# Two chained transformer blocks on eight cores: the first loads in halves, three reads moved forward, two banks exchanged

## The chip, the cores and the metric

The kernel runs on all 8 cores of one Trainium2 chip, every core with the same program and its own 128 of the 1024 tokens to deliver. The metric is the device time of the slowest core, in microseconds, as the median of several runs. The kernel before takes 478.19 us (three runs, 477.79 to 478.51).

## The reference

Two blocks follow each other on a sequence of 1024 tokens with 1024 features. The first normalizes the tokens, projects them, and mixes three branches: window means over past tokens, a stick-breaking attention with 8 heads, and an attention to 256 memory rows. The second applies a short convolution mixer and then a sliding-window attention with a sink. Cut to what the change touches:

```python
h = rmsnorm(x, norm_g[l])
proj = jnp.einsum('bsd,de->bse', h, w_in[l])
(pool_v, pool_gate, sb_q, sb_k, sb_v, sb_gate, mem_q, mem_gate) = jnp.split(proj, split_points, axis=-1)
y_pool = pool_mixer(pool_v, pool_w[l], pool_scale[l]) * jax.nn.silu(pool_gate)
y_sb = stick_breaking_attention(heads(sb_q), heads(sb_k), heads(sb_v))      # per block of 128 queries:
#   z = q @ k * scale; log_a = log_sigmoid(z) + cum[-1] - cum; a = exp(log_a); out = a @ v
y_mem = memory_attention(mem_q, mem_k, mem_v, q_norm_g, k_norm_g)            # softmax over 256 rows
x = x + jnp.concatenate([y_pool, y_sb * silu(sb_gate), y_mem * silu(mem_gate)], -1) @ w_out[l]
...
x = x + short_conv_mixer(x, ...)
q, z = jnp.split(rmsnorm_2(x, ln_g) @ w_in, 2, axis=-1)                     # sliding window block
o = softmax_with_sink(rope(rmsnorm_2(q)), k_band) @ v_band
x = x + (o * jax.nn.silu(z)) @ w_out
```

All values are float32. A product that has to be exact is done as three matmuls: the operands are split into a rounded high part and the remainder, and high times high, high times low and low times high are added up.

## The kernel before, in words

Features lie on the 128 partitions, tokens along the rows. The 1024 features are 8 chunks of 128 (`KC`). Everything is written out by hand in the order of each engine; engines wait for each other by semaphores.

**The value stage** comes first. It projects the values of all 1024 tokens: for every chunk `k` of features and each of three parts (high tokens with high weights, low tokens with high weights, high tokens with low weights) there are 6 matmuls of 512 columns, one for each of the first 6 blocks `j` of 128 tokens (`value_steps`, line 2044), so 18 in a chunk. The last two blocks follow alone. SyncE issues the loads in one queue: the small vectors, then token chunk 0 (`tokens(0)`, 128 x 1024, line 392), the weights of chunks 0 and 1 (`value_weights(0)`, four loads of 128 x 256, line 397), token chunk 1, the weights of chunks 2 and 3, and so on. ScalarE copies each token chunk scaled into the high part (`tokens_hi`, line 756), each pair of weight chunks (`value_weights_hi`, line 752) and squares the tokens (line 762). VectorE makes the low parts (`tokens_lo`, line 1278; `value_weights_lo`, line 1273). TensorE waits in each chunk for the high parts, then the low tokens, then the low weights.

**The units.** After it, 16 units `u` run the stick-breaking attention, one for each pair of heads, query block and half of the keys. In each unit TensorE transposes the products (`turn`, line 1718), computes the scores of the next unit (`scores`, line 1702) and adds the values (`attend`, line 1732); ScalarE applies the sigmoid (`betas`, line 638) and the rounded copy of the transposed products (`weights_hi`, line 645); VectorE makes their remainder (`weights_low`, line 1113) and the running products of the next unit (`products`, a scan, line 1106). All other work of the first block is placed beside these steps: each engine has a function `beside(u, at)` that says what it does at place `at` of unit `u`. In units 10 to 12 this is: the attention gates (`gate_read`, line 1082, which takes a projection out of a bank), the memory scores (`memory_scores`, line 1834), their maxima on VectorE (`memory_max`, line 1239), their exponentials on ScalarE (`memory_exp`, line 738, behind a load of the function table), the transposed probabilities (`memory_turn`, line 1846), the two tokens ahead of the core's own (called halo: `halo_hi` line 672, `halo_lo` line 1168, `halo_sum` line 1174, `halo_out` line 1183) and the inputs of the window means (`pool_read`, line 1082). On ScalarE `output_low` (line 652) stands at the head of each even unit.

**Banks.** PSUM has 8 banks. The table `USES` lists, in order, every use of a bank and its number; a use waits until the one before it on the same bank is read (`open_bank`).

**The end.** The sliding-window block multiplies the core's own 128 tokens with weights in pairs of blocks (`own_pair`, line 2139): queries `bq0` to `bq3`, gates `bz0` to `bz3`, and the output. ScalarE takes each gate pair out of its bank (`gate_read` of ScalarE, line 964). Between the gates stand transposes of the queries (`query_turn`, use `qr1`, line 2158) and of the probabilities (`band_turn`, line 2197).

Of the kernel before, what the change touches and what calls it, by code (L numbers as in the profile page):

```python
# [5 lines left out]
F32 = mybir.dt.float32  # L6
# [77 lines left out]
for _n, _b in enumerate(IN_ORDER):  # L84
# [108 lines left out]
def build(nc, xT, memT, wall, poolw, consts, vecs, gainq, cnt, win, rope, ropeq, out):  # L193
    ctx = ExitStack()
    with ctx:
# [172 lines left out]
        def _(sy):  # L368
# [21 lines left out]

            def tokens(k):
                sy.dma_start(xin[:, k, :], xT[:, k, :]).then_inc(sig(f"x_in{k}"), 16)
# [18 lines left out]

            sy.dma_start(vec[:, :], vecs).then_inc(sig("vec_in"), 16)
            tokens(0)
            value_weights(0)
            tokens(1)
            value_weights(1)
            tokens(2)
# [204 lines left out]
        def _(sc):  # L622
# [125 lines left out]
            def value_weights_hi(q):  # L748

                ks = slice(2 * q, 2 * q + 2)  # L750
                sc.wait_ge(sig(f"v_in{q}"), 16 * PAIRS)
                sc.activation(values[0][:, :, ks, :], values[2][:, :, ks, :], ACT.Copy).then_inc(sig("wv_hi"), 1)  # L752

            def tokens_hi(k):
# [26 lines left out]
            sc.preload_act_table_set("natural_log_exp_and_others")  # L781
            sc.wait_ge(sig("vec_in"), 16)
            for k in range(KC):
                tokens_hi(k)
                if k == 0:
                    value_weights_hi(0)
                tokens_square(k)
                if k % 2 and k < KC - 1:
                    value_weights_hi(k // 2 + 1)
# [24 lines left out]
            def beside(u, at):  # L814
# [252 lines left out]
        def _(ve):  # L1067
# [80 lines left out]
            def gate_read(use, c):  # L1148
                scaled(ybuf[:, c, :], use, rbc[:, T0:], W)
# [120 lines left out]
            def value_weights_lo(q):  # L1270
                ks = slice(2 * q, 2 * q + 2)
                ve.wait_ge(sig("wv_hi"), q + 1)
# [3 lines left out]
            def tokens_lo(k):  # L1276
                ve.wait_ge(sig("xh_hi"), k + 1)
                ve.scalar_tensor_tensor(xl[:, k, :], xin[:, k, :], vec[:, V_G1 + k:V_G1 + k + 1], xh.bitcast(F32)[:, k, :],
                                        ALU.mult, ALU.subtract).then_inc(sig("xh_lo"), 1)

# [21 lines left out]
            ve.wait_ge(sig("vec_in"), 16)  # L1302
            for k in range(KC):
                tokens_lo(k)
                if k == 0:
                    value_weights_lo(0)
                else:
                    tokens_sum(k)
                if k % 2 and k < KC - 1:
                    value_weights_lo(k // 2 + 1)  # L1310
# [39 lines left out]
            def beside(u, at):  # L1350
                if (u, at) == (0, 3):
                    key_read(1, 1)
# [15 lines left out]
                if (u, at) == (5, 3):  # L1368
                    query_read(2)
# [10 lines left out]
                if (u, at) == (8, 2):  # L1380
                    key_read(3, 1)
                if (u, at) == (8, 3):
# [4 lines left out]
                if (u, at) == (9, 3):  # L1387
# [11 lines left out]
                if (u, at) == (11, 3):  # L1399
# [6 lines left out]
                if (u, at) == (12, 3):  # L1406
                    halo_out()
                    memory_max(2)
# [11 lines left out]
                if (u, at) == (14, 2):  # L1420
                    gate_read("sg3", 5)
                if (u, at) == (14, 3):
# [4 lines left out]
                if (u, at) == (15, 3):  # L1427
                    gate_read("pg1", 1)
                    memory_out(3)
# [4 lines left out]
            for u in range(UNITS):  # L1434
                beside(u, 0)
                weights_low(u, 0)
                if u and u % 2 == 0:
                    output_sum(u // 2 - 1)
                beside(u, 1)
                if u + 1 < UNITS:  # L1440
                    products(u + 1, (0,))
                beside(u, 2)
                weights_low(u, 1)
                if u + 1 < UNITS:
                    products(u + 1, (1,))
                beside(u, 3)
            output_sum(UNITS // 2 - 1)
# [204 lines left out]
        def _(pe):  # L1652
# [393 lines left out]
            for k in range(KC):  # L2046
                for part in range(3):
                    if part == 0:
                        pe.wait_ge(sig("wv_hi"), k // 2 + 1)
                        pe.wait_ge(sig("xh_hi"), k + 1)  # L2050
                    else:
                        pe.wait_ge(*((sig("xh_lo"), k + 1) if part == 1 else (sig("wv_lo"), k // 2 + 1)))
# [300 lines left out]
```

## Time and profile before

| | |
|---|---|
| runs, median (lowest to highest) | 478.19 us (477.79 to 478.51) |
| the profiled execution | 477.67 us |
| its span on the slowest core, core 2 | 475.9 us (others 472.6 to 475.2) |
| TensorE busy | 453.5 us, 95% of the span |
| ScalarE, VectorE, GpSimd busy | 219.8, 211.8 and 182.6 us |
| granted TensorE clock, core by core | 1.0, 0.993, 1.0, 1.0, 0.993, 0.996, 0.992, 0.996 |
| first matmul of core 2 | 12.3 us after the start |

The span runs from the first to the last instruction of a core; the rest of the execution's time lies around it. A busy TensorE need not be at its peak. The lists of waits say for how long an engine stood idle before a line and whose result ended that.

### The profile page before, as it was taken

What the parts mean: (1) busy time and instruction counts of PE and PEld (TensorE: products, weight loads), DVE (VectorE), ACT (ScalarE), POOL (GpSimd) and SP (SyncE); (2) the same over time, 40 slices, a digit from 0 to 9 for tenths busy, and PEclk for the clock granted to TensorE, in tenths of its full rate; (3) what the DMA queues carried; (4) which work ended last, traced back from release to release, by engine and by line L of the source; (5) the groups of instructions that cost most, each with busy time, mean ns of one, the idle gap of its engine ahead of it and who ended that gap; (6) DMA issues with size and microseconds to landing.
All of it is one profiled execution on the core that took longest, in us unless ns stands there. A gap on an engine that the chain in (4) does not pass through costs nothing.

```text
span 475.9 us, 7168 instructions; the slowest of 8 cores (472.6 to 475.9 us)
## 1 busy us (share of the span) xinstructions
PE 453.5 (95%) x2806; PEld 393.4 (83%) x2806; DVE 211.8 (44%) x395; ACT 219.8 (46%) x394; POOL 182.6 (38%) x114
## 2 busy tenths in 40 slices
PE   0999999999999999889999999999999999998997
PEld 0788878877788778668898899999999998787785
DVE  1994354445554466457633434333333221634322
ACT  2970563633425645678321555444444742335600
POOL 0003023303324105576810529998888720011300
DMA  7970444132023022210833655555555699960001
GB/s 144 294 240 0 131 158 155 49 129 90 0 69 110 0 90 95 79 55 9 259 114 85 201 177 176 179 178 179 180 186 193 181 301 339 340 251 12 1 0 46
DMA packets 21882, 65.13 MB, mean 137 GB/s; under 512 B 3164, under 2 KB 6876, under 8 KB 21848
## 3 DMA queue, kind: packets, MB, share of 16 engines
q1 hardware_dynamic: 21848, 64.67, 42.7%
q8 instruction: 23, 0.38, 0.3%
q14 instruction: 11, 0.09, 0.1%
HBM read 62.04 MB, written 0.52 MB: 131 GB/s over the span
## 4 chain that ended last, share of the span: by engine, by line
PE 89%; DVE 4%; ACT 3%; DMA 2%; issue 1%; SPq 0%; DVEq 0%; ACTq 0%
PE ps L1674 14%; PE ps L1675 14%; PE ps L1676 14%; PE ps L2044 10%; PE ps L2139 8%; PE ps L1903 6%; PE ps L1881 3%; PE ps L1702 3%; PE ps L1732 3%; PE ps L1718 2%; DMA weights_in_a<-in_w 2%; PE ps L2124 1%; PE ps L2208 1%; PE ps L1686 1%; PE ps L1753 1%
## 5 line engine op out<-in xcount | busy, mean ns | idle before, releaser
L478 POOL TENSOR_TENSOR weights_a<-weights_in_a,weights_a 128x1024 fp32r<-128x1024 f32 x44 | 105.0, 2397 | 123.4 <-ACT weights_a L626 123.1
L1675 PE MATMUL ps<-xl,weights_a 128*128 128x258 f32 (+3 forms) x376 | 111.7, 297 | 0.0
L1675 PEld LDWEIGHTS ps<-xl,weights_a 128*128 128x128 f32 x376 | 71.2, 189 | 1.5
L1674 PE MATMUL ps<-xh,weights_a 128*128 128x258 f32 (+3 forms) x200 | 64.2, 321 | 0.9 <-DVE h_split L1168 0.9
L1676 PE MATMUL ps<-xh,weights_a 128*128 128x258 f32 (+3 forms) x200 | 61.9, 309 | 0.0
L626 ACT ACTIVATE weights_a<-weights_in_a 128x1024 fp32r<-128x1024 f32 x44 | 46.1, 1055 | 30.1 <-DMA weights_in_a<-in_w 30.1
L1674 PE MATMUL ps<-xl,weights_a 128*128 128x258 f32 (+1 forms) x176 | 50.0, 284 | 0.0
L1676 PE MATMUL ps<-xl,weights_a 128*128 128x258 f32 (+1 forms) x176 | 49.5, 281 | 0.0
L1113 DVE TENSOR_TENSOR split_a<-ps,split_a 128x512 fp32r<-128x512 f32 (+1 forms) x32 | 21.0, 656 | 59.0 <-ACT split_a L645 59.0
L2044 PE MATMUL ps<-weights_a,xh 128*128 128x512 f32 x128 | 34.9, 404 | 12.3 <-ACT weights_a L752 12.3
L1674 PEld LDWEIGHTS ps<-xh,weights_a 128*128 128x128 f32 x200 | 37.7, 188 | 8.1 <-issue 6.7
L2044 PEld LDWEIGHTS ps<-weights_a,xh 128*128 128x128 f32 x128 | 25.0, 196 | 17.6 <-ACT weights_a L752 12.3
L1676 PEld LDWEIGHTS ps<-xh,weights_a 128*128 128x128 f32 x200 | 37.6, 188 | 2.1
L645 ACT ACTIVATE split_a<-ps 128x512 fp32r<-128x512 f32 (+1 forms) x32 | 18.3, 572 | 39.2 <-PE ps L1718 39.0
L478 POOL TENSOR_TENSOR weights_b<-weights_in_b,weights_b 128x1024 fp32r<-128x1024 f32 x14 | 33.5, 2402 | 5.5 <-ACT weights_b L626 5.5
L1676 PEld LDWEIGHTS ps<-xl,weights_a 128*128 128x128 f32 x176 | 33.6, 191 | 0.0
L1674 PEld LDWEIGHTS ps<-xl,weights_a 128*128 128x128 f32 x176 | 33.2, 189 | 0.0
L1675 PE MATMUL ps<-xl,weights_b 128*128 128x256 f32 (+1 forms) x112 | 31.6, 282 | 0.0
L549 POOL TENSOR_TENSOR st<-st,sm 128x1024 f32<-128x1024 f32 x4 | 7.6, 1895 | 59.8 <-DVE sm L1607 59.8
L1674 PE MATMUL ps<-xl,weights_b 128*128 128x256 f32 (+1 forms) x80 | 22.8, 285 | 0.0
L1676 PE MATMUL ps<-xl,weights_b 128*128 128x256 f32 (+1 forms) x80 | 22.5, 281 | 0.0
L626 ACT ACTIVATE weights_b<-weights_in_b 128x1024 fp32r<-128x1024 f32 x14 | 14.8, 1058 | 14.7 <-DMA weights_in_b<-in_w 14.7
(272 smaller groups left out, 939.9 us busy)
## 6 DMA issues: line engine op xcount, KB each, us to landing
weights_in_a<-in_w SPq DMA_DIRECT2D x70, 512.0 KB, 4.4
weights_in_b<-in_w SPq DMA_DIRECT2D x20, 512.0 KB, 4.5
xin<-in_x SPq DMA_DIRECT2D x8, 512.0 KB, 9.2
weights_in_c<-in_w SPq DMA_DIRECT2D x8, 512.0 KB, 10.1
weights_in_a<-in_w SPq DMA_DIRECT2D x16, 128.0 KB, 8.0
vback<-vtok SPq DMA_DIRECT2D x4, 448.0 KB, 3.5
xs<-in_x SPq DMA_DIRECT2D x1, 1032.0 KB, 9.6
weights_in_e<-in_w SPq DMA_DIRECT2D x2, 512.0 KB, 14.4
```

The source lines that it names most:

```text
L478: pool.tensor_tensor(wlo[s][:, :, :], wraw[s][:, :, :], whf[s][:, :, :], ALU.subtract).then_inc(sig(f"w_lo{s}"), 1)
L626: weight_hi(sc, lambda o, i: sc.activation(o, i, ACT.Copy), b)
L645: sc.activation(split_a[h][:, c0 // P:, 0, :], ps[:, TURN_BANK, c0:].rearrange("p (b q) -> p b q", q=P), ACT.Copy).then_inc(sig("a_hi"), 1)
L1113: ve.tensor_tensor(split_a[h][:, c0 // P:, 1, :], ps[:, TURN_BANK, c0:].rearrange("p (b q) -> p b q", q=P), split_a[h].bitcast(F32)[:, c0 ...
L1674: pe.matmul(dst, whi[s][:, k, :], a, start=(n == 0), stop=False)
L1675: pe.matmul(dst, whi[s][:, k, :], z, start=False, stop=False)
L1676: ins = pe.matmul(dst, wlo[s][:, k, :], a, start=False, stop=(n == KC - 1))
L1702: ins = pe.matmul(ps[:, Z_BANK + h, c0:], qraw[p % 3][own, own_queries(u)], kraw[p % 3][own, first:first + HALF - c0], start=True, stop=ha ...
L1732: ins = pe.matmul(ps[:, VALUE_BANK, 2 * P * h:2 * P * h + 2 * P], vst[:, 2 * p + h, j, :], split_a[h][:, c // P, :, :].rearrange("p s q -> ...
L1903: ins = pe.matmul(bank(use, slice(0, W)), wraw[s][:, k, :], ybuf[:, k, :], start=(n == 0), stop=(n == KC - 1))
L2044: return pe.matmul(bank(use), x[:, k, P * j:P * j + P], values[w][:, :, k, :], start=start, stop=stop)
L2139: ins = pe.matmul(bank(use, slice(0, 2 * P)), tokens[:, k, :], raw[s][:, :, k, :], start=(k == 0 and not adds), stop=(k == KC - 1), skip_g ...
```

## The change

It has four parts.

1. The first token chunk is loaded, copied and split in two halves of 512 tokens, and the weights of chunks 0 and 1 in one piece each (`first_weights`, 128 x 128 from each of four blocks) where they were loaded as a pair.
2. SyncE waits until the weights of chunk 1 are in before it issues those of chunks 2 and 3 and all that follows.
3. On VectorE the places of `beside` get a fifth: what stood at place 3, behind the second half of the next unit's products, stands at 4, and place 3 lies ahead of it. In unit 10 the read of gate `sg2` stays at 3; the halo halves go ahead of the first maxima; in unit 12 the read of the pool values goes right behind the first split. On ScalarE the second exponentials go from the head of unit 12 to the end of unit 11.
4. The second gate pair (`bz1`) gets bank 4 and the second query transposes (`qr1`) bank 6, which were the other way round.

```diff
-         ("bz0", 6), ("t0", 7), ("tb0", 5), ("bz1", 6), ("qr1", 4), ("t1", 7), ("tb1", 5), ("s2", 0), ("sb2", 1),
+         ("bz0", 6), ("t0", 7), ("tb0", 5), ("bz1", 4), ("qr1", 6), ("t1", 7), ("tb1", 5), ("s2", 0), ("sb2", 1),
...
+            def first_weights(k):
+                for p in range(PAIRS):
+                    sy.dma_start(values[2][:, p, k, :], wall[B_V[p]][:, P * k:P * k + P]).then_inc(sig(f"v_first{k}"), 16)
...
-            tokens(0)
-            value_weights(0)
+            tokens(0, slice(0, HALF))
+            first_weights(0)
+            tokens(0, slice(HALF, S))
+            first_weights(1)
             tokens(1)
+            sy.wait_ge(sig("v_first1"), 16 * PAIRS)
             value_weights(1)
...
+            first_tokens_hi(0)
+            first_weights_hi(0)
+            first_tokens_hi(1)
+            first_weights_hi(1)
             for k in range(KC):
-                tokens_hi(k)
-                if k == 0:
-                    value_weights_hi(0)
+                if k:
+                    tokens_hi(k)
                 tokens_square(k)
...
                     copy_hi(B_MG[1])
-                if (u, at) == (12, 0):
                     memory_exp(1)
...
+                if (u, at) == (10, 4):
+                    halo_lo()
                     memory_max(0)
-                if (u, at) == (11, 0):
-                    halo_lo()
...
-                if (u, at) == (12, 2):
-                    pool_read(1)
...
                 weights_low(u, 0)
+                if u == 12:
+                    pool_read(1)
...
                 weights_low(u, 1)
+                beside(u, 3)
                 if u + 1 < UNITS:
                     products(u + 1, (1,))
-                beside(u, 3)
+                beside(u, 4)
...
+                    weights_turn = k + 1 if k < 2 else k // 2 + 2
                     if part == 0:
-                        pe.wait_ge(sig("wv_hi"), k // 2 + 1)
-                        pe.wait_ge(sig("xh_hi"), k + 1)
+                        pe.wait_ge(sig("wv_hi"), weights_turn)
+                        pe.wait_ge(sig("xh_hi"), k + 2 if k else 1)
...
+                        if k == 0 and j == 4 and part < 2:
+                            pe.wait_ge(sig(("xh_hi", "xh_lo")[part]), 2)
```

The queue of SyncE at the start of the program, with the waits that stand at an instruction, before:

```order
L412 DMA vec<-in_vecs 128x88
L392 DMA xin<-in_x 128x1024
L397 DMA weights_in_a<-in_w 128x256 x4
L392 DMA xin<-in_x 128x1024
L397 DMA weights_in_a<-in_w 128x256 x4
L392 DMA xin<-in_x 128x1024 x2
```

and now:

```order
L418 DMA vec<-in_vecs 128x88
L393 DMA xin<-in_x 128x512
L398 DMA weights_in_a<-in_w 128x128 x4
L393 DMA xin<-in_x 128x512
L398 DMA weights_in_a<-in_w 128x128 x4
L393 DMA xin<-in_x 128x1024
L403 DMA weights_in_a<-in_w 128x256 [waits v_first1]
L403 DMA weights_in_a<-in_w 128x256 x3
L393 DMA xin<-in_x 128x1024 x2
```

The first token chunk has become two halves with the weights of chunk 0 between them, and the second weight group of old has become one that waits for the weights of chunk 1.

VectorE from the end of unit 10 to the head of unit 11, before (`mq` is the scan of the products, `ybuf` the gate read, `msm` the maxima, `h_split` the halo halves, `split_a` the split):

```order
L1113 TENSOR_TENSOR split_a_84<-ps,split_a_84 128x3x128
L1106 SCALAR_TENSOR_TENSOR mq<-ps,mq,cst 128x512
L1082 TENSOR_TENSOR ybuf<-ps,rbc 128x258
L1239 TENSOR_REDUCE msm<-ps 128x2 x2
L1168 TENSOR_TENSOR h_split<-ps,h_split 128x4x16
L1168 TENSOR_TENSOR h_split<-ps,h_split 128x2x16
L1113 TENSOR_TENSOR split_a_83<-ps,split_a_83 128x4x128
```

and now:

```order
L1136 TENSOR_TENSOR split_a_84<-ps,split_a_84 128x3x128
L1105 TENSOR_TENSOR ybuf<-ps,rbc 128x258
L1129 SCALAR_TENSOR_TENSOR mq<-ps,mq,cst 128x512
L1191 TENSOR_TENSOR h_split<-ps,h_split 128x4x16
L1191 TENSOR_TENSOR h_split<-ps,h_split 128x2x16
L1262 TENSOR_REDUCE msm<-ps 128x2 x2
L1136 TENSOR_TENSOR split_a_83<-ps,split_a_83 128x4x128
```

The gate read has passed the scan, and the halo halves have passed the maxima.

VectorE in unit 12, before (`ylow` and `ysb` are the sums of the attention's output, `xv` the pool values, the small `msm` the reciprocals, `h_y` the halo output):

```order
L1113 TENSOR_TENSOR split_a_83<-ps,split_a_83 128x4x128
L1123 TENSOR_TENSOR ylow<-ps,ylow 64x256
L1125 TENSOR_TENSOR ysb_89<-ps,ylow 64x128 x2
L1245 RECIPROCAL msm<-msm 128x4
L1106 SCALAR_TENSOR_TENSOR mq<-ps,mq,cst 128x512
L1082 TENSOR_TENSOR xv<-ps,rbc 128x274
L1113 TENSOR_TENSOR split_a_84<-ps,split_a_84 128x4x128
L1106 SCALAR_TENSOR_TENSOR mq<-ps,mq,cst 128x512
L1183 COPY h_y<-ps 64x8 x2
```

and now:

```order
L1136 TENSOR_TENSOR split_a_83<-ps,split_a_83 128x4x128
L1105 TENSOR_TENSOR xv<-ps,rbc 128x274
L1146 TENSOR_TENSOR ylow<-ps,ylow 64x256
L1148 TENSOR_TENSOR ysb_89<-ps,ylow 64x128 x2
L1268 RECIPROCAL msm<-msm 128x4
L1129 SCALAR_TENSOR_TENSOR mq<-ps,mq,cst 128x512
L1136 TENSOR_TENSOR split_a_84<-ps,split_a_84 128x4x128
L1129 SCALAR_TENSOR_TENSOR mq<-ps,mq,cst 128x512
L1206 COPY h_y<-ps 64x8 x2
```

The read of the pool values has moved from behind the first scan to right behind the first split; the rest keeps its order.

## Rows read from the trace of the kernel before

**Rows 1.** The page's first line: the span of the slowest core.
```profile
span 475.9 us, 7168 instructions; the slowest of 8 cores (472.6 to 475.9 us)
```

**Rows 2.** Waits of TensorE, core 2: total us, times, longest us.
```profile
PE ps L2044 <- ACT weights_a L752: 12.3, 1, 12.3
PE ps L2139 <- ACT zg L964: 1.8, 1, 1.8
...
PE ps L1834 <- DVE xv L1082: 0.6, 1, 0.6
```

**Rows 3.** Timeline of the first 30 us: start, duration, engine, line, count, [idle before].
```profile
1.65 1.85 SPq L397 DMA_DIRECT2D weights_in_a<-in_w  x4
...
4.02 4.42 SPq L397 DMA_DIRECT2D weights_in_a<-in_w  x4
7.43 1.15 ACT L756 ACTIVATE xh<-xin,vec 128x1024 fp32r<-128x1024 f32 x1 [5.40 <-DMA xin<-in_x]
...
11.18 1.06 ACT L752 ACTIVATE weights_a<-weights_in_a 128x1024 fp32r<-128x1024 f32 x1 [2.61 <-DMA weights_in_a<-in_w]
...
12.29 2.93 PE L2044 MATMUL ps<-weights_a,xh 128*128 128x512 f32 x6 [12.29 <-ACT weights_a L752]
...
16.62 1.15 ACT L756 ACTIVATE xh<-xin,vec 128x1024 fp32r<-128x1024 f32 x1 [0.26 <-DMA xin<-in_x]
...
21.80 2.88 PE L2044 MATMUL ps<-weights_a,xh 128*128 128x512 f32 x12
```

**Rows 4.** Loads from 0 to 40 us: rate by microsecond; KB each, us to landing.
```profile
GB/s 0 19 96 135 242 119 92 92 223 163 276 277 211 227 356 377 354 241 306 399 404 280 167 180 161 234 354 317 261 366 351 311 238 164 68 0 0 0 0 0
...
xin<-in_x SPq DMA_DIRECT2D x8, 512.0 KB, 9.2
...
vec<-in_vecs SPq DMA_DIRECT2D x1, 44.0 KB, 2.1
```

**Rows 5.** Timeline of TensorE in units 10 to 12.
```profile
191.48 1.13 PE L1834 MATMUL ps<-km,ybuf 64*128 64x256 f32 x8 [1.40 <-DVE ybuf L1082]
...
194.18 0.36 PE L1674 MATMUL ps<-xh,weights_a 128*128 128x274 f32 x1 [0.91 <-DVE h_split L1168]
...
212.37 0.63 PE L1718 MATMUL ps<-cst,mq 128*128 128x128 f32 x4 [1.43 <-DVE split_a L1113]
...
217.21 0.63 PE L1846 MATMUL ps<-cst,xw 128*128 128x128 f32 x4 [0.22 <-DVE h_y L1183]
```

**Rows 6.** Timeline of VectorE in units 10 to 12.
```profile
189.74 1.27 DVE L1106 TENSOR_TENSOR_SCAN mq<-ps,mq,cst 128x512 f32<-128x512 f32 x1
...
193.82 0.31 DVE L1168 TENSOR_TENSOR h_split<-ps,h_split 128x64 fp32r<-128x64 f32 x2
...
205.55 1.29 DVE L1239 TENSOR_REDUCE msm<-ps 128x2 f32<-128x512 f32 x2 [0.23 <-PE ps L1834]
...
214.62 0.42 DVE L1082 TENSOR_TENSOR xv<-ps,rbc 128x274 f32<-128x274 f32 x1
```

**Rows 7.** Timeline of ScalarE in units 10 to 12.
```profile
191.33 0.30 ACT L672 ACTIVATE h_split<-ps 128x64 fp32r<-128x64 f32 x2
...
204.61 1.04 ACT L626 ACTIVATE weights_a<-weights_in_a 128x1024 fp32r<-128x1024 f32 x1
...
207.78 1.28 ACT L738 ACT_TABLE_LOAD   x1
...
210.89 0.61 ACT L645 ACTIVATE split_a<-ps 128x512 fp32r<-128x512 f32 x1
```

**Rows 8.** Unit 12: stretch, length; busy PE, PEld, DVE, ACT, POOL; clock, DMA, GB/s.
```profile
211.53:217.07 5.54, 4.00 (x28) 3.10 (x28) 5.38 (x11) 5.30 (x7) 4.38 (x6) 1.00 0.31 98
```
**Rows 9.** Timeline of TensorE and ScalarE near the end.
```profile
426.58 3.62 PE L2139 MATMUL ps<-weights_in_b,xw 128*128 128x256 f32 x16
...
432.21 0.48 ACT L964 ACTIVATE zg<-ps,rown 128x256 f32<-128x256 f32 x1
```

**Rows 10.** The same table for core 1, units 10 to 12.
```profile
180.00:220.00 40.00, 35.65 (x230) 28.25 (x228) 20.30 (x37) 26.44 (x56) 22.81 (x21) 0.91 0.21 62
```

More of the change, by code:

```diff
@@ L389, in pair, with tokens @@
                         .then_inc(sig(f"pair_in{s}"), 16)
-            def tokens(k):
-                sy.dma_start(xin[:, k, :], xT[:, k, :]).then_inc(sig(f"x_in{k}"), 16)
+            def tokens(k, part=slice(0, S)):
+                done = "x_rest" if part.start else f"x_in{k}"
+                sy.dma_start(xin[:, k, part], xT[:, k, part]).then_inc(sig(done), 16)
+            def first_weights(k):
+                for p in range(PAIRS):
+                    sy.dma_start(values[2][:, p, k, :], wall[B_V[p]][:, P * k:P * k + P]).then_inc(sig(f"v_first{k}"), 16)
             def value_weights(q):
@@ L752, in value_weights_hi, with first_weights_hi, first_tokens_hi @@
                 sc.activation(values[0][:, :, ks, :], values[2][:, :, ks, :], ACT.Copy).then_inc(sig("wv_hi"), 1)
+            def first_weights_hi(k):
+                sc.wait_ge(sig(f"v_first{k}"), 16 * PAIRS)
+                sc.activation(values[0][:, :, k, :], values[2][:, :, k, :], ACT.Copy).then_inc(sig("wv_hi"), 1)
+            def first_tokens_hi(a):
+                part = slice(HALF * a, HALF * a + HALF)
+                sc.wait_ge(sig("x_rest" if a else "x_in0"), 16)
+                sc.activation(xh[:, 0, part], xin[:, 0, part], ACT.Copy, scale=vec[:, V_G1:V_G1 + 1]).then_inc(sig("xh_hi"), 1)
             def tokens_hi(k):
@@ L1271, in value_weights_lo, with first_weights_lo, tokens_lo @@
                 ks = slice(2 * q, 2 * q + 2)
-                ve.wait_ge(sig("wv_hi"), q + 1)
+                ve.wait_ge(sig("wv_hi"), q + 2)
                 ve.tensor_tensor(values[1][:, :, ks, :], values[2][:, :, ks, :], values[3][:, :, ks, :], ALU.subtract)\
                     .then_inc(sig("wv_lo"), 1)
[L1276 to L1279, printed above, removed]
+            def first_weights_lo(k):
+                ve.wait_ge(sig("wv_hi"), k + 1)
+                ve.tensor_tensor(values[1][:, :, k, :], values[2][:, :, k, :], values[3][:, :, k, :], ALU.subtract)\
+                    .then_inc(sig("wv_lo"), 1)
+            def tokens_lo(k, part=slice(0, S), turn=0):
+                ve.wait_ge(sig("xh_hi"), turn or k + 2)
+                ve.scalar_tensor_tensor(xl[:, k, part], xin[:, k, part], vec[:, V_G1 + k:V_G1 + k + 1],
+                                        xh.bitcast(F32)[:, k, part], ALU.mult, ALU.subtract).then_inc(sig("xh_lo"), 1)
             def tokens_sum(k):
@@ L1302, in _ @@
             ve.wait_ge(sig("vec_in"), 16)
-            for k in range(KC):
+            tokens_lo(0, slice(0, HALF), 1)
+            first_weights_lo(0)
+            tokens_lo(0, slice(HALF, S), 2)
+            first_weights_lo(1)
+            for k in range(1, KC):
                 tokens_lo(k)
[L1305 to L1308, printed above, removed]
+                tokens_sum(k)
                 if k % 2 and k < KC - 1:
@@ L1350, in beside @@
             def beside(u, at):
-                if (u, at) == (0, 3):
+                if (u, at) == (0, 4):
                     key_read(1, 1)
@@ L1367, in beside @@
                     memory_key_term()
-                if (u, at) == (5, 3):
+                if (u, at) == (5, 4):
                     query_read(2)
@@ L1381, in beside @@
                     key_read(3, 1)
-                if (u, at) == (8, 3):
+                if (u, at) == (8, 4):
                     query_read(3)
@@ L1386, in beside @@
                     halo_weights()
-                if (u, at) == (9, 3):
+                if (u, at) == (9, 4):
                     gate_read("sg0", 2)
@@ L1398, in beside @@
                     memory_den(0)
-                if (u, at) == (11, 3):
+                if (u, at) == (11, 4):
                     halo_sum()
@@ L1403, in beside @@
                     memory_den(1)
-                if (u, at) == (12, 2):
-                    pool_read(1)
-                if (u, at) == (12, 3):
+                if (u, at) == (12, 4):
                     halo_out()
@@ L1421, in beside @@
                     gate_read("sg3", 5)
-                if (u, at) == (14, 3):
+                if (u, at) == (14, 4):
                     memory_probs(5)
@@ L1426, in beside @@
                     gate_read("pg0", 0)
-                if (u, at) == (15, 3):
+                if (u, at) == (15, 4):
                     gate_read("pg1", 1)
@@ L2047, in _ @@
                 for part in range(3):
+                    weights_turn = k + 1 if k < 2 else k // 2 + 2
                     if part == 0:
-                        pe.wait_ge(sig("wv_hi"), k // 2 + 1)
-                        pe.wait_ge(sig("xh_hi"), k + 1)
+                        pe.wait_ge(sig("wv_hi"), weights_turn)
+                        pe.wait_ge(sig("xh_hi"), k + 2 if k else 1)
                     else:
-                        pe.wait_ge(*((sig("xh_lo"), k + 1) if part == 1 else (sig("wv_lo"), k // 2 + 1)))
+                        pe.wait_ge(*((sig("xh_lo"), k + 2 if k else 1) if part == 1 else (sig("wv_lo"), weights_turn)))
                     for j in range(6):
+                        if k == 0 and j == 4 and part < 2:
+                            pe.wait_ge(sig(("xh_hi", "xh_lo")[part]), 2)
                         ins = value_steps(j, f"v{j}", part, k, k + part == 0, (k, part) == (KC - 1, 2))
```

## The prediction

> **What bounds the kernel now.** I read the page's first line for the slowest core and its span, core 2 with 475.9 us [rows 1], then what TensorE waits for on that core [rows 2]. TensorE has little idle time after its first matmul, so an edit pays only where it takes away one of its waits. The waits are one of 12.3 us before the first matmul, and eight short ones; the change touches the first and six of the others. So I read next the timeline of the first 30 us [rows 3] with the loads of that time [rows 4], the timelines of TensorE, VectorE and ScalarE around units 10 to 12 [rows 5 to 7], and the end of the kernel [rows 9]. The reader is to see in [rows 3] that the first matmul, at 12.29, stands right behind ScalarE's copy of the first weights, which stands behind their landing at 11.18; and in [rows 5] that four of the short waits are on VectorE results that stand late in VectorE's own order.
>
> The profiled execution took 477.67 us, 1.8 more than this span; the median of the runs is 478.19, 0.52 above it. I sum against 477.67 and add the 0.52 back at the end, since nothing says that the change alters it.
>
> **The start.** Before, the first matmul needs all of token chunk 0 (512 KB) and the weights of chunks 0 and 1 (4 loads of 128 KB). Afterwards it needs the first half of the tokens (256 KB) and the weights of chunk 0 alone (4 loads of 64 KB). In bytes the first matmul's needs, with the 44 KB of vectors, go from 1.09 to 0.57 MB.
> - The rate. Adding up the per-microsecond rates in [rows 4], 0.74 MB had moved when token chunk 0 was in (7.4 us) and 1.51 MB when the first weights were in (11.2 us). Each time 0.2 to 0.4 MB of later loads had moved too. So 0.57 MB that are wanted are in when about 0.57 + 0.3 = 0.87 MB have moved, by the same rates at 8.4 us.
> - The copy. A 128x512 copy on ScalarE takes 0.61 (the row at 210.89 in [rows 7]), against 1.06 for the copy now. So the first matmul starts at about 9.0. I allow 0.3 for rows of 512 B in place of 1 KB and take 9.3: **3.0 us** earlier.
> - Bounds. Not before 6.2: the four weight loads are issued by 3.5 (1.65 + 1.85 [rows 3]), the quickest landing is that of the vectors, 2.1 [rows 4], then 0.6. Not later than 11.8: the weights land at 11.18 as now. The estimate lies nearer the middle than either.
> - What is late next: token half 1, wanted by the fifth matmul. It is 0.83 MB into the queue, so lands by the same count at about 9.7, is copied by 10.4; the fifth matmul comes 4 x 0.45 = 1.8 after the first, at 11.1. It is hidden.
>
> **The wait put into SyncE's queue.** The weights of chunks 2 and 3 are now issued when those of chunk 1 are in, about 11.2 us (they end at the same 1.09 MB as the first weights do now), instead of from 4.02 on [rows 3]. Behind this wait stand all the later token chunks, all the later weights and the constants. The cover: chunks 0 and 1 on TensorE. Chunk 2 begins in the 12-matmul row at 21.80, after six of them, at 23.2; that is 10.9 after the first matmul. Starting at 9.3 it wants token chunk 2 copied at 20.2. The copy of chunk 2 ends now at 16.62 + 1.15 = 17.8, 5.4 before its use. Afterwards the four weight issues end at 13.1 and chunk 2 is issued at 13.5, not 8.5. While SyncE waits, the DMA engines still have token chunk 1 (512 KB, about 2 us at 250 GB/s), and a new issue takes 2.1 until data are in; so I take a hole of some 1 us in the stream, and chunk 2 copied at 19. That leaves 1 us of cover. Without it (chunk 2 taking the median of 9.2 from its issue, [rows 4]) it would land at 22.7 and be copied at 23.9: a stall of 3.7. Later chunks follow at 4.1 each and have more cover, as the chunk loads now run ahead.
>
> The Trainium skill's page "DMA: Bandwidth & Descriptors", section "Measured (HBM→SBUF, 128 partitions, SWDGE, issued from GpSimd)", advises to batch loads to 1 MiB and calls transfers under 64 KB descriptor-dominated; the first weights become four loads of just 64 KB. By that rule halving the bytes would hardly shorten the load. The trace shows 128 KB and 512 KB loads in the same queue only under load, and none of 64 KB, so it can neither confirm nor refute it; it is rival A.
>
> **Units 10 and 11.** TensorE waits 1.40 before the scores at 191.48, for the bank that VectorE's gate read frees [rows 5]. VectorE does a scan of 1.27 first, from 189.74 [rows 6]. In the new order the gate read (0.4) goes first: it ends at 190.15, TensorE starts at about 190.3, 1.2 earlier. The scan is late by 0.4, and its reader (the scores of unit 12) comes after 197, hidden. The next wait, 0.91 before 194.18, is for the halo halves, which now go ahead of the two maxima. They need ScalarE's halo copy, 191.33 + 0.30 [rows 7], so they end at about 191.95 (0.31 for both [rows 6]). TensorE needs 194.18 - 0.91 - 191.48 = 1.79 from the scores to that point and arrives at 192.1: nothing is left of it. Together **2.1 us** (1.2 if only the first part works, at most 2.3).
>
> **Unit 12.** TensorE waits 1.43 before 212.37, 0.6 before the scores at 215, 0.22 before 217.21 [rows 2, 5]. The first is for VectorE's split, held by ScalarE: between the output copy and the split's copy at 210.89 stand a table load at 207.78 and four exponentials, 3.1 in all [rows 7]. These move ahead of the output copy: they start behind the weight copy of 204.61 + 1.04, at 205.65. The maxima they read end at 205.55 + 1.29 = 206.8 [rows 6], the table load at 206.9, the exponentials 1.8 later at 208.75; the output copy takes at most 0.6, so the split's copy is done at 209.96 instead of 211.50, and VectorE's split 0.7 later, before TensorE is free (212.37 - 1.43 = 210.94). That wait goes. But VectorE becomes the bound: from 211.53 to 217.07 it is busy 5.38 of 5.54 [rows 8], up to the halo output for which TensorE waits at 217.21. All of that stays and only begins 1.5 earlier. In addition the read of the pool values (0.42, at 214.62 [rows 6]) now stands second; its matmuls end at 210.94, so VectorE stands idle for 0.3, and the output sums, the scans of unit 13 and the halo output are queued behind it. The chain ends 1.2 earlier, and TensorE with it: **1.2 us**, of 2.3 waited; 1.1 remains at the halo output. Bounds: 0 (the pool read holds VectorE as long as it gains) and 2.3.
>
> **The two banks.** The second gate pair (L2139) waits 1.8 for ScalarE's read of the first, at 432.21 + 0.47 [rows 2, 9], because both have bank 6. On bank 4 it may start at once, about 431.1. Its 16 matmuls take 3.6 [rows 9], so the turn of the queries, now on bank 6, comes at 434.6, long after 432.7. The third gate pair then needs bank 4 back, from a gate read that follows the query copy on ScalarE, some 1.5 before the pair comes. **1.8 us**, at least 0.
>
> Sum: 3.0 + 2.1 + 1.2 + 1.8 = 8.1. 477.67 - 8.1 + 0.52 = **470.1 us**. All later work follows TensorE, so I expect none of it to be given back.
>
> **The rivals.**
> - A, the small loads land no earlier: start gain 12.29 - 11.8 = 0.5, so 472.6. For it: the first 8 us run at about 100 GB/s, less than half of the later rate, so something other than bytes may count. Against: tokens and weights finish in proportion to the bytes.
> - B, SyncE's wait starves chunk 2: the stall of 3.7 eats the start's gain, 478.19 - 5.1 + 0.7 = 473.8. For it: cover of only 1 us. Against: the loads behind have less in front of them.
> - C, slower than before: as B, and the broken stream of matmuls keeps TensorE at the lower clock. Core 1 ran at a granted 0.91 from 180 to 220 with TensorE busy 35.65 of 40 [rows 10], so modest gaps can bring it to 1.2 GHz. A chunk takes 18 matmuls, 4.3 at 0.24 each (the row at 21.80), and about twice that at 0.45 (12.29 [rows 3]). From one and a half extra chunks at 1.2 GHz beyond B, 4.4 / 4.0, it is slower than now; three give 473.8 + 12 = 485.8.
> - D, in unit 12 nothing is gained, as VectorE is held by the pool read: 471.3.
> - E, faster: the first matmul at the earliest that chunk 2 allows, 17.8 - 10.9 = 6.9, a gain of 5.4, and 467.7. Cores whose clock fell as core 1's would gain beside it, but the slowest core has 1.00 [rows 8].
>
> **How the numbers follow.** Forecast 0.58 (its own range 469 to 471.3), A 0.10, B 0.11, C 0.03, D 0.06, E 0.12. The range reaches from E to B, 467.6 to 473.9. A measurement of this kernel can tell about 0.2%, 1.0 us, from no change; all cases but C are faster by more, and between B and C lies little: faster 0.96, same 0.01, slower 0.03.
>
> **What would show it.** The first matmul of the slowest core near 9.3 (right: 8 to 10.5; A: 11.5 or more). No TensorE wait between chunks 1 and 2 (B: several us there, on a copy that waits for a load). At units 10 to 12 the waits on the gate read, the halo halves and the split gone, and a longer one, near 1.1, in front of the turn that waits for the halo output (L1846 before). No wait on L2139. The forecast is wrong if a wait of over 1 us appears in the value stage, or if the granted clock falls there.

## The result, and the profile after

The changed kernel takes 472.58 us (median of 7 runs), the kernel before, on the same chip, 478.51 (7 runs). In some executions, of either kernel, the cores of one die or both ran at a lower clock and took longer; without these the medians are 471.71 (5 runs) and 478.35 (6), and every ratio and every time named below is of the others. The ratio of the two kernels is 0.9866, 95% interval 0.9848 to 0.9885: faster by 6.4 us (5.5 to 7.3 of 478), where 8.1 were forecast.

The profiled execution took 471.71 us. The first lines of its page (the span of the slowest core, now core 3; the busy time of each engine) answer to [rows 1]:

```profile
span 469.9 us, 7177 instructions; the slowest of 8 cores (466.1 to 469.9 us)
PE 454.4 (97%) x2806; PEld 393.6 (84%) x2806; DVE 212.3 (45%) x397; ACT 220.5 (47%) x396; POOL 181.9 (39%) x114
```

The waits of TensorE on that core (line waited at, releaser, us in total, times, longest) answer to [rows 2]:

```profile
PE ps L2074 <- ACT weights_a L768: 7.2, 1, 7.2
PE ps L2074 <- ACT xh L777: 2.9, 1, 2.9
PE ps L1876 <- DVE h_y L1206: 1.2, 1, 1.2
PE ps L1783 <- DVE hq L1165: 0.7, 1, 0.7
...
PE ps L1864 <- DVE ybuf L1105: 0.2, 1, 0.2
PE ps L2074 <- ACT xh L773: 0.2, 1, 0.2
```

The lines have new numbers: the value matmul L2044 is now L2074, the halo output's turn L1846 is L1876, the memory scores L1834 are L1864, the gate pair L2139 is L2172. The wait before the first matmul is shorter than forecast. The waits on the gate read (but 0.2), the halo halves, the split, the pool values and the second gate pair are gone, and 1.2 stands before the halo output. But a wait of 2.9 us has appeared in the value stage, on a copy of tokens; the prediction had named just that as a sign against it. The timeline of the start shows how it comes about (start, duration, engine, line, count, idle time before), and answers to [rows 3]:

```profile
6.56 0.63 ACT L768 ACTIVATE weights_a<-weights_in_a 128x512 fp32r<-128x512 f32 x1 [0.21 <-DMA weights_in_a<-in_w]
7.25 2.07 PE L2074 MATMUL ps<-weights_a,xh 128*128 128x512 f32 x4 [7.25 <-ACT weights_a L768]
...
9.69 1.75 SPq L403 DMA_DIRECT2D weights_in_a<-in_w  x4
...
11.47 0.90 SPq L393 DMA_DIRECT2D xin<-in_x  x2
...
17.15 1.06 ACT L763 ACTIVATE weights_a<-weights_in_a 128x1024 fp32r<-128x1024 f32 x1 [3.89 <-DMA weights_in_a<-in_w]
...
19.67 1.15 ACT L777 ACTIVATE xh<-xin,vec 128x1024 fp32r<-128x1024 f32 x1 [1.47 <-DMA xin<-in_x]
...
20.96 2.14 PE L2074 MATMUL ps<-weights_a,xh 128*128 128x512 f32 x6 [2.91 <-ACT xh L777]
...
22.90 2.65 PE L2074 MATMUL ps<-weights_a,xl 128*128 128x512 f32 x6
```

SyncE stands at its wait until 9.69; the weights of chunks 2 and 3 that it then issues are copied at 17.15, 7.5 later, and the tokens of chunk 2, issued from 11.47, at 19.67. In between little moved. In one table by stretch (length; busy time of PE, PEld, DVE, ACT, POOL; granted clock, DMA share, GB/s) the changed kernel, core 3:

```profile
10.00:14.00 4.00, 4.00 (x15) 3.21 (x15) 2.62 (x4) 3.26 (x4) 0.00 (x0) 1.00 0.55 58
14.00:28.00 14.00, 11.09 (x42) 8.64 (x41) 7.46 (x7) 6.78 (x7) 0.00 (x0) 0.88 0.97 245
```

and the kernel before, core 2, in the first of these stretches:

```profile
10.00:14.00 4.00, 1.71 (x4) 1.42 (x5) 1.22 (x1) 2.82 (x3) 0.00 (x0) 1.00 0.94 248
```

From 10 to 14 us 58 GB/s moved where 248 moved before: 0.76 MB less, more than a token chunk. Cut in two, the stretch shows that the DMA engines were mostly idle in its first half only. The changed kernel, core 3:

```profile
10.00:12.00 2.00, 2.00 (x7) 1.52 (x7) 0.97 (x2) 2.00 (x3) 0.00 (x0) 1.00 0.26 66
12.00:14.00 2.00, 2.00 (x10) 1.68 (x9) 1.66 (x2) 1.26 (x2) 0.00 (x0) 1.00 0.84 49
```

From 12 to 14 the new loads were under way and the DMA engines busy 0.84 of the time, yet they moved 49 GB/s; the kernel before moved 219 in the same 2 us at a share of 0.95. On the seven other cores of the changed kernel that half has shares of 0.60 to 0.85 and 41 to 102 GB/s.

In the table above, the second row's clock, 0.88, says that TensorE then ran part of the next stretch at 1.2 GHz: six matmuls took 2.65 at 22.90, where twelve take 2.88 at the higher clock [rows 3].

So I split each core's time at the start of the 145th matmul, the first one behind the eight chunks. On the slowest core it stood at 47.64 before (core 2) and stands at 47.19 now (core 3): 0.45 of the 5.0 us that the first matmul is earlier are left. Over the eight cores nothing is left: the first matmul comes 2.7 us earlier in the mean (10.16 before, 7.43 now), the 145th 0.3 later (45.05 and 45.39). What follows it took 427.7 to 428.2 before on the cores whose clock stayed at 1.00 near 211 us, 429.0 to 430.4 on those where it fell, as on core 1 in [rows 10]; now 422.2 to 422.8 on all eight. 0.45 and 5.5 make the 5.95 by which the two spans differ.

### The profile page after: what moved, and what is told of

It reads as the page before. It is cut to its first block, busy times and chain, and to the rows that moved or that the text cites. A ratio compares the mean times of both kernels' runs of the same rounds, so it can differ in the third digit from the quotient of the medians.

```text
span 469.9 us, 7177 instructions; the slowest of 8 cores (466.1 to 469.9 us)
## 1 busy us (share of the span) xinstructions
PE 454.4 (97%) x2806; PEld 393.6 (84%) x2806; DVE 212.3 (45%) x397; ACT 220.5 (47%) x396; POOL 181.9 (39%) x114
## 4 chain that ended last, share of the span: by engine, by line
PE 90%; DVE 3%; DMA 3%; issue 1%; SPq 1%; ACT 1%; DVEq 0%
PE ps L1704 14%; PE ps L1705 14%; PE ps L1706 14%; PE ps L2172 9%; PE ps L2074 8%; PE ps L1933 6%; PE ps L1732 3%; PE ps L1911 3%; PE ps L1762 3%; PE ps L1748 3%; DMA xin<-in_x 2%; PE ps L2157 1%; PE ps L2241 1%; PE ps L1716 1%; PE ps L1783 1%
## 5 line engine op out<-in xcount | busy, mean ns | idle before, releaser
L2074 PE MATMUL ps<-weights_a,xh 128*128 128x512 f32 x128 | 36.0, 410 | 10.4 <-ACT weights_a L768 7.2
L2074 PEld LDWEIGHTS ps<-weights_a,xh 128*128 128x128 f32 x128 | 24.8, 196 | 16.6 <-ACT weights_a L768 7.2
L1762 PE MATMUL ps<-split_a,vst 128*128 128x256 f32 x120 | 21.6, 299 | 0.0
```

The lines of the kernel that those rows point to most:

```text
L1762: ins = pe.matmul(ps[:, VALUE_BANK, 2 * P * h:2 * P * h + 2 * P], vst[:, 2 * p + h, j, :], split_a[h][:, c // P, :, :].rearrange("p s q -> ...
L2074: return pe.matmul(bank(use), x[:, k, P * j:P * j + P], values[w][:, :, k, :], start=start, stop=stop)
```

## The experiments

Two theories of the start stood against each other first. W: SyncE's wait eats what the early loads gain. U: units and banks bring less than the sum says, and the start its part. The diffs are against the kernel named in the sentence ahead of them.

**Units and banks alone** (against the changed kernel: the loads, copies and waits of the start as they were before).

```diff
-            tokens(0, slice(0, HALF))
-            first_weights(0)
-            tokens(0, slice(HALF, S))
-            first_weights(1)
+            tokens(0)
+            value_weights(0)
             tokens(1)
-            sy.wait_ge(sig("v_first1"), 16 * PAIRS)
             value_weights(1)
```

> The kernel before with parts 3 and 4 alone (units 10 to 12 and the two banks); loads and their copies as before. Theory W (the wait in SyncE's queue gives most of the start's gain back: in the changed kernel TensorE stands 1 to 3 us in front of chunk 2): parts 3 and 4 bring all of their 5.1 us, so 478.5 - 5.1 = 473.4, range 472.7 to 474.2; all TensorE waits but the first as in the changed kernel (1.2 before L1846, 0.7, 0.4, 0.2). Rival U (the start brings its 3 us and the gain in the units is given back later): 475.5.

Measured: 470.97 us, ratio 0.9873 (0.9849 to 0.9897). That is the gain of the whole change (0.9866) within the intervals. What follows the 145th matmul takes 422.2 to 422.8 on every core, as in the changed kernel. It came out 2.4 below W's time, but 1.25 of these are the chip's: the kernel before took 477.25 there, and W had started from 478.5. By the ratio 6.1 us were gained (4.9 to 7.2), where 5.1 were summed; whether the sum had left something out is what the kernels on the clock below ask.

**The start alone** (against the changed kernel: bank table, VectorE's and ScalarE's places in units 10 to 12 as before).

```diff
-         ("bz0", 6), ("t0", 7), ("tb0", 5), ("bz1", 4), ("qr1", 6), ("t1", 7), ("tb1", 5), ("s2", 0), ("sb2", 1),
+         ("bz0", 6), ("t0", 7), ("tb0", 5), ("bz1", 6), ("qr1", 4), ("t1", 7), ("tb1", 5), ("s2", 0), ("sb2", 1),
...
-                if u == 12:
-                    pool_read(1)
...
-                beside(u, 3)
                 if u + 1 < UNITS:
                     products(u + 1, (1,))
-                beside(u, 4)
+                beside(u, 3)
```

> The kernel before with parts 1 and 2 alone (first loads in halves, SyncE's wait for the weights of chunk 1). Theory W: first matmul at 6.5 to 8.7, but 1 to 3 us of waiting before chunk 2 and on some cores the granted clock at 0.5 right behind it, so only about 0.8 us are gained: 477.7, range 476.5 to 478.5. Rival U: 3 us gained, 475.5.

Measured: 477.53 us, ratio 1.0002 (0.9991 to 1.0013): nothing, less even than W's 0.8, and not U's 3. Its slowest core, core 5, shows why: the first matmul at 6.7, and then

```profile
PE ps L2074 <- ACT weights_a L768: 6.7, 1, 6.7
PE ps L2074 <- ACT xh L777: 2.3, 1, 2.3
PE ps L2172 <- ACT zg L988: 1.8, 1, 1.8
PE ps L1748 <- DVE split_a L1137: 1.4, 1, 1.4
```

**The wait taken out** (against the changed kernel).

```diff
             tokens(1)
-            sy.wait_ge(sig("v_first1"), 16 * PAIRS)
             value_weights(1)
```

> The changed kernel without SyncE's wait: the weights of chunks 2 and 3 are issued straight behind token chunk 1. Theory W: first matmul 6.5 to 9 as in the changed kernel, no TensorE wait before chunk 2 (the copy of its tokens done at about 17 to 18), clock at full: 469.0, range 468.3 to 470.0. Rival N (the wait is needed, as the later loads take bandwidth from the first ones): first matmul at 9 to 10, or a wait of 1 to 2 us within chunks 0 and 1: 471.5 to 473.

Measured: 469.77 us, ratio 0.9842 (0.9821 to 0.9863), 0.8 above the middle that W gave and within its range; N's time is refuted, with the first matmul at 6.9 to 8.2. Six cores wait at most 0.8 us before chunk 2, four of them not at all; but core 2 waits 1.5 and 0.5 before chunks 1 and 2, and core 4 2.0 before chunk 2. The 145th matmul starts at 42.4 to 45.4.

**The wait on chunk 0's weights instead** (against the changed kernel).

```diff
-            sy.wait_ge(sig("v_first1"), 16 * PAIRS)
+            sy.wait_ge(sig("v_first0"), 16 * PAIRS)
```

> The changed kernel with SyncE waiting for the weights of chunk 0 instead of chunk 1. They land some 2.7 us earlier (6.5 to 8.0 against 9.0 to 9.8 on the slow cores). Theory W, the hole in the stream of loads is as long as the wait: stall before chunk 2 falls by 2 to 2.7 us, to 0 to 0.5: 469.5, range 468.8 to 470.5. Rival O (the hole is not the wait's, but the small loads' own): stall stays at 1.5 to 3 us, 472.0 to 473.

Measured: 469.24 us, ratio 0.984 (0.9807 to 0.9873), W's time. On core 4 SyncE gets on at 7.29, where it got on at 9.23 in the changed kernel, and the same two stretches read:

```profile
10.00:14.00 4.00, 4.00 (x14) 3.15 (x13) 2.49 (x3) 3.12 (x4) 0.00 (x0) 1.00 0.91 180
14.00:28.00 14.00, 13.39 (x59) 10.79 (x59) 10.82 (x10) 11.13 (x12) 0.00 (x0) 1.00 0.98 288
```

180 GB/s in place of 58, and the granted clock stays at 1.00, on all cores. The 145th matmul starts at 42.6 to 43.7; the longest wait in the stage is 1.4. The last two kernels together show that the place of the wait, not the small loads, took the start's gain: in the mean of the cores the 145th matmul starts at 43.7 without the wait and at 43.1 with it on chunk 0's weights, against 45.4.

**Chunk 2's tokens ahead of the wait** (against the changed kernel), to see whether it is the empty queue alone.

```diff
             tokens(1)
+            tokens(2)
             sy.wait_ge(sig("v_first1"), 16 * PAIRS)
             value_weights(1)
-            tokens(2)
             tokens(3)
```

> The changed kernel with one load moved: the tokens of chunk 2 are issued ahead of SyncE's wait, the weights of chunks 2 and 3 still behind it. Theory Q: the stall before chunk 2 came from the DMA queue running empty while SyncE waited; with 512 KB more in the queue it does not run empty, the stall before chunk 2 is at most 0.5 us on every core, the value stage of the slowest core ends by 45.0 (47.2 in the changed kernel), 470.0 us, range 469.0 to 470.8. Theory R: the bytes that chunk 2 needs set its start, whatever their order; the stall stays between 1.5 and 3 us on most cores, now on the weights of chunks 2 and 3 in place of the tokens, 472.5 us.

Measured: 470.91 us, ratio 0.9857 (0.9833 to 0.988): neither theory fits (Q had no wait over 0.5, R had 472.5). Cores 3 and 4 do not wait before chunk 2, the six others wait 0.3 to 2.2; the 145th matmul starts between 42.6 and 46.7. Its slowest core, core 1:

```profile
10.60 1.75 SPq L403 DMA_DIRECT2D weights_in_a<-in_w  x4
...
18.23 1.06 ACT L763 ACTIVATE weights_a<-weights_in_a 128x1024 fp32r<-128x1024 f32 x1 [3.50 <-DMA weights_in_a<-in_w]
...
19.20 1.13 ACT L777 ACTIVATE xh<-xin,vec 128x1024 fp32r<-128x1024 f32 x1
...
20.47 1.97 PE L2074 MATMUL ps<-weights_a,xh 128*128 128x512 f32 x6 [2.20 <-ACT xh L777]
```

The tokens are now in early (ScalarE copies them without a wait), but in ScalarE's order the copy of the weights stands ahead of theirs, and the weights behind SyncE's wait again come 7.6 us after they are issued. So the line that the wait names is the token copy, and the load that held it stands one step further back. In the changed kernel the tokens were late as well: their copy, at 19.67, waited 1.47 for them behind the copy of the weights.

**The clock near 211 us.** Four kernels ask what the units and the banks do each, and what the extra gain is.

The banks alone (against the kernel before), and the new order of units 10 to 12 alone (against the kernel before):

```diff
-         ("bz0", 6), ("t0", 7), ("tb0", 5), ("bz1", 6), ("qr1", 4), ("t1", 7), ("tb1", 5), ("s2", 0), ("sb2", 1),
+         ("bz0", 6), ("t0", 7), ("tb0", 5), ("bz1", 4), ("qr1", 6), ("t1", 7), ("tb1", 5), ("s2", 0), ("sb2", 1),
```

```diff
-                if (u, at) == (12, 0):
                     memory_exp(1)
...
+                if (u, at) == (10, 4):
+                    halo_lo()
                     memory_max(0)
...
+                if u == 12:
+                    pool_read(1)
...
+                beside(u, 3)
                 if u + 1 < UNITS:
                     products(u + 1, (1,))
-                beside(u, 3)
+                beside(u, 4)
```

> The kernel before with part 4 alone, the two banks. Theory: the wait of 1.8 before L2139 goes and no other comes: 477.6 - 1.8 = 475.8, range 475.0 to 476.5; the granted clock still falls to 0.5 near 211 us on about half of the cores. Rival: the query turn, now on the first gate pair's bank, waits in its place: 477.0 or more.

> The kernel before with part 3 alone, the order in units 10 to 12. Theory K (the waits there also bring the granted clock down near 211 us, on 5 of 8 cores before and on none with parts 3 and 4): 3.3 us of waits go and the fall of the clock with them, 1.2 us on the cores that had it: 477.6 - 4.4 = 473.2, range 472.4 to 473.9, no clock of 0.5 near 211. Rival L (the fall comes from something else there): 3.3 us alone, 474.3 to 474.6, the clock still falls on several cores.

Measured: banks alone 475.97 and 476.73 us, too few for a ratio. In its trace the clock falls near 211 on six of the eight cores, and the wait on the bank is gone; on the two others what follows the 145th matmul takes 425.3 and 426.0, some 2 less than before. Units alone: 471.98 to 473.4, ratio 0.9905 (0.9857 to 0.9953), 423.7 to 424.6 behind the 145th matmul on all cores, some 3.7 less than before where the clock held (3.3 was the sum of the two terms), and no fall near 211 on any core, as K had it. Behind the 145th matmul, units alone and units with banks differ by 1.7, the banks' 1.8.

Then units and banks, with the second exponentials put back to the head of unit 12, so that of the short waits only the one on the split returns:

```diff
+                if (u, at) == (12, 0):
                     memory_exp(1)
```

> Parts 3 and 4 on the loads of before (as the run with units and banks), with the second exponentials of ScalarE back at the head of unit 12. Theory: the wait of 1.4 before the turn (L1718) is back and the one before the probabilities' turn (L1846) falls from 1.2 to 0.2, with one of up to 0.3 before the scores, so 0.2 to 0.6 slower than the 471.1 with the exponentials early, as VectorE's chain sets the end of unit 12 either way: 471.3 to 471.7 if the clock does not fall near 211, 472.5 if it does. Rival, as the prediction's sum has it: 1.2 us slower, 472.3, with the waits adding up to 2.3 again.

Measured: 473.15 to 473.5 us, ratio 0.9917 (0.989 to 0.9944), by the ratios 2 us slower than units and banks (the intervals just touch). The waits of core 1 and its table from 180 to 220 us:

```profile
PE ps L1719 <- DVE split_a L1113: 1.4, 1, 1.4
PE ps L1754 <- DVE hq L1142: 0.7, 1, 0.7
...
180.00:220.00 40.00, 38.33 (x247) 30.36 (x246) 21.35 (x40) 29.22 (x61) 23.94 (x23) 0.91 0.20 65
```

and that of the changed kernel, core 1:

```profile
180.00:220.00 40.00, 38.61 (x276) 31.22 (x275) 23.84 (x43) 30.60 (x63) 27.08 (x24) 1.00 0.23 76
```

The wait of 1.4 on the split is back, the wait of 1.2 on the halo output is gone: as waits they differ by 0.25, so the rival with 2.3 of waits is refuted. But the clock is 0.91 as in [rows 10], and it fell near 211 on all eight cores, for 3.41 us on seven and 6.83 on this one; what follows the 145th matmul takes 423.9 to 425.9, 1.6 more than with the exponentials early where the fall is the short one. So some 1.3 of what moving the exponentials brings, by this subtraction, is the clock, not the wait. Over all profiles, it fell near 211 on 23 of 32 cores of the four kernels that have the split's wait of 1.4 in unit 12 (before, start alone, banks alone, exponentials back) and on none of the 64 of the eight others. The wait alone does not settle it: with the same 1.4, it fell on all eight cores with the exponentials back, and on 15 of 24 in the three other kernels.

**A better kernel.** With the wait on chunk 0's weights, two reads of VectorE one place earlier: the halo output in unit 12, which the 1.2 of wait was for, and a read of the queries in unit 8.

```diff
+                if (u, at) == (8, 3):
+                    query_read(3)
                 if (u, at) == (8, 4):
-                    query_read(3)
                     memory_key_norm()
...
+                if (u, at) == (12, 3):
+                    halo_out()
                 if (u, at) == (12, 4):
-                    halo_out()
                     memory_max(2)
```

> The changed kernel with SyncE waiting for the weights of chunk 0, and two more reads of VectorE moved from place 4 to place 3, ahead of the scan: the halo output in unit 12 and the read of the last queries in unit 8. Theory V (the 1.2 us that TensorE still waits in front of the turn in unit 12 are VectorE's order, and so are the 0.7 before the halo scores): both waits go to 0.2 or less, and from the end of chunk 7 to the end it takes 420.7 in place of 422.5; 468.3, range 467.5 to 469.2. Rival S (the scans, now later, are what TensorE then waits for, before L1748 or the scores): only 0.5 gained, 469.5.

Measured: 468.32 us, ratio 0.9821 (0.9783 to 0.9859), V's time. The waits of core 0:

```profile
PE ps L2076 <- ACT weights_a L768: 6.3, 1, 6.3
PE ps L2076 <- ACT xh L777: 2.6, 2, 1.5
PE ps L1750 <- DVE split_a L1136: 0.5, 1, 0.5
PE ps L2193 <- DVEq L1614: 0.4, 1, 0.4
```

The wait on the halo output and the 0.7 before L1783 are gone, 0.5 on a split is new; what follows the 145th matmul takes 420.9 to 421.7, some 1.2 less than in the changed kernel, where V had 1.8 and S 0.5. In the value stage a wait of 3.1 us is left on core 6, and the clock fell behind it. The same kernel with chunk 2's tokens ahead of the wait:

```diff
             tokens(1)
+            tokens(2)
             sy.wait_ge(sig("v_first0"), 16 * PAIRS)
             value_weights(1)
-            tokens(2)
             tokens(3)
```

> The kernel with the wait on chunk 0's weights and the two reads put earlier, and also with the tokens of chunk 2 issued ahead of the wait. Theory Q: where a stall before chunk 2 was left (up to 3.1 us on one core), it goes; 468.0 us, range 467.2 to 468.8, faster than the version without this move by 1 us. Theory R: no difference to that version, 469.0 us, stalls of 1 to 3 us left on some cores.

Measured: 468.74 us, ratio 0.9812 (0.9794 to 0.983): no difference to the version without it, as R said; seven cores still wait 1 to 2 us at once for a copy of tokens. By the ratios, these two kernels beat the changed one by some 2.2 and 2.6 us, though the interval of the first still touches that of the change.

## Why the prediction was right or wrong, step by step

- **The first matmul** (forecast 9.3, bounds 6.2 and 11.8): 7.25 on the slowest core, 6.5 to 8.7 over the cores. The count of bytes held (0.87 MB were to have moved; about 0.9 had at 6.5 us); what was too low was the rate, taken from [rows 4] of core 2, which had moved 99 GB/s in the first 8 us, the seven other cores 121 to 177. Against the mean of the eight cores the first matmul gained 2.7, close to the 3.0. Rival A is refuted, as no core has it later than 8.7; the 64 KB loads of core 3 landed 2.8 us after their issue in the median, the later 128 KB ones 7.3 (the first stood ahead in an emptier queue, so size alone is not what the two medians compare). The Trainium skill's page "DMA: Bandwidth & Descriptors", section "Measured (HBM→SBUF, 128 partitions, SWDGE, issued from GpSimd)", calls transfers under 64 KB descriptor-dominated and advises loads of 1 MiB and more; the prediction's reading of it, that halving the loads would hardly shorten them, is not borne out by these loads from SyncE.
- **The wait in SyncE's queue** is the step that failed, and the term mis-sized is the start's: 3.0 forecast, 0.45 measured between the slowest cores, and nothing in the kernel with the start alone. The order of events was right, and SyncE got on even before the 11.2 that I took. What was wrong is the hole "of some 1 us": it is the 4 us at 58 GB/s shown above, 2 of them with the DMA engines mostly idle and 2 with loads that moved slowly. I reckoned with 4.4 from the issue of chunk 2 (13.5) to its landing (17.9), about half of the 9.2 that [rows 4] has for a token chunk; it took 8.2. Of the cover of 1 us nothing was left. So rival B's mechanism came true (stall forecast 3.7, measured 0.8 to 2.9 over the cores), and a part of C's on cores 0 and 3: 3.41 us at 1.2 GHz behind the stall. (In C's price, 4.4 / 4.0 is 1.1 extra chunks, not one and a half.)
- **Units 10 and 11** (2.1): right. The 1.40 and the 0.91 of [rows 5] have become 0.2 and nothing, 2.1 in all. VectorE and TensorE in the changed kernel, core 3:

```profile
189.28 0.42 DVE L1105 TENSOR_TENSOR ybuf<-ps,rbc 128x258 f32<-128x258 f32 x1
189.61 1.27 DVE L1129 TENSOR_TENSOR_SCAN mq<-ps,mq,cst 128x512 f32<-128x512 f32 x1
189.84 1.14 PE L1864 MATMUL ps<-km,ybuf 64*128 64x256 f32 x8 [0.22 <-DVE ybuf L1105]
```

- **Unit 12** (1.2): right in the sum of its waits (2.3 before, 1.2 now), and worth more than they are. The split's wait went, VectorE stands idle 0.32 before the pool values where 0.3 was said, and 1.16 remains before the halo output where 1.1 was said:

```profile
208.27 0.44 DVE L1105 TENSOR_TENSOR xv<-ps,rbc 128x274 f32<-128x274 f32 x1 [0.32 <-PE ps L1706]
...
213.18 0.63 PE L1876 MATMUL ps<-cst,xw 128*128 128x128 f32 x4 [1.16 <-DVE h_y L1206]
```

  Which move brought it was wrong: with the exponentials put back but the pool read early, only the split's 1.4 is waited for in unit 12, so of the waits VectorE's new order, in which the sum had the pool read as a cost, brought 0.8 and the exponentials 0.25.

  What the sum left out is the clock. I wrote that the slowest core has 1.00 and that cores like core 1 would gain beside it. But the clock fell on five of the eight cores, which then took 1.0 to 2.5 us longer behind the value stage than the mean of the three others, and the profiled execution was an exception: of the 19 runs of the kernel before that went with the experiments, the slowest core had a clock below 1.00 in 18. Against those, units and banks bring more than against core 2: 6.1 us by the ratio of the kernel with these alone (4.9 to 7.2), where 5.1 were summed. Rival D is refuted.
- **The banks** (1.8): right, 1.7 between units alone and units with banks. The second gate pair starts without a wait, ahead of ScalarE's reading of the first, and so does the third:

```profile
426.88 3.62 PE L2172 MATMUL ps<-weights_in_b,xw 128*128 128x256 f32 x16
...
428.19 0.48 ACT L987 ACTIVATE zg<-ps,rown 128x256 f32<-128x256 f32 x1
...
433.41 3.62 PE L2172 MATMUL ps<-weights_in_c,xw 128*128 128x256 f32 x16
```

The time fell into the range, between the forecast (470.1) and B (473.8), because two errors lay against each other: the start brought 2.6 less than its term, and the rest, in the runs, about 1 more than its three (6.1 by the ratio, 4.9 to 7.2, for 5.1), mostly through the clock. That the total came out this near the forecast, with a term of 3.0 missing, is luck. E's 467.7 was the time of a start without the stall, and the two best kernels come near it only with the reads moved as well.

Left open: why the loads behind a wait come so slowly, though the DMA engines are busy from 12 to 14 us, and come no sooner with 512 KB more in the queue ahead of them; why single cores wait 2 to 3 us before chunk 2 without the late wait (whether the cores' loads hinder each other wasn't tried); and why the clock fell behind some of these waits and not behind others as long.

## What to carry to other kernels

In this kernel a wait in the queue that issues loads cost from its end to the landing of what stands behind it, 7.5 us for the first weights and 10.0 for the tokens behind them, not the time that the queue stands idle; so put the median from issue to landing into the sum, and count the cover against that. Where the first work of a kernel is made earlier, look at once for what is late next, and measure the end of the stage, not its first instruction. And before a wait is priced by its length, read the granted clock of every core behind it, since the slowest core of one profile need not be the one that has paid.

## What the runs showed of the hardware

- Behind SyncE's wait, the DMA engines of core 3 were busy 0.84 of the 2 us from 12 to 14 and moved 49 GB/s; in the kernel before, core 2, a share of 0.95 in the same 2 us went with 219 GB/s. A high share is no sign of a high rate.
- One wait of 1.4 us of TensorE, in a stretch where it was busy 38.33 of 40 us, went with a fall from 2.4 to 1.2 GHz on eight of eight cores; a wait of 1.2 some 4 us later in the same unit, busy 38.61 of 40, on none of eight. In three other kernels the same wait of 1.4 went with the fall on 15 of 24 cores.
- In the value stage waits of 2 to 3 us were followed by 3.41 us at 1.2 GHz on some cores only: on cores 0 and 3 of the changed kernel (waits up to 2.9), not on its core 7, which had waited 2.7.
